# A hybrid decoder step on one core: the order of the attention loop, a wait in the FFN, and GpSimd as second asker for cache pages

## The edit

TensorE's order in a turn of the attention loop, the place of its wait for the last hidden tiles, VectorE's `prepare` and the askers for the pages are changed. GpSimd's load of the small weights has another wait, and `kk_norm`, `mla_sum_ready`, `omla_out` and `o_rows` count on semaphores that their engine shares with other events.

```diff
+NEAR = 12
@@ SyncE, samples 2 to 7
-                                page_table[0:1, b * JS:b * JS + JS], engines=(mybir.EngineType.SP,))
+                                page_table[0:1, b * JS:b * JS + NEAR], engines=(mybir.EngineType.SP,))
                             for j, page in enumerate(numbers):
-                                if b == 3 and j == 12:
-                                    sp.wait_ge(*signal("qlat_ready").at(H))
-                                    sp.sem_inc(signal("record_free").sem, 1)
@@ GpSimd
-                wait_apart(pool, signal("gu_loaded0").at(1))
+                wait_apart(pool, signal("gate_ready0").at(3))
                 signal("small_loaded").by(pool.dma_start(small[:], t["small"][layer]))
...
                 stored.by(pool.dma_start(t["o_shift"][layer], shift_out))
+                for b in range(2, NS):
+                    wait_apart(pool, signal("pv_ready").at(b - 3) if b > 3 else signal("proj_ready").at(18))
+                    if b == 3:
+                        wait_apart(pool, signal("qlat_ready").at(H))
+                    _, numbers = nc.values_load_multi_w_load_instructions(
+                        page_table[0:1, b * JS + NEAR:b * JS + JS], engines=(mybir.EngineType.Pool,))
+                    for j, page in enumerate(numbers):
+                        signal(f"past_far_loaded{b % RECORDS}").by(
+                            pool.dma_start(pages(b, 3)[:, j, :], t["pages"][layer, page]))
                 wait_apart(pool, signal("sv_tok_ready").at(1))
@@ TensorE, down loop
-                wait_apart(pe, *(signal(f"hidden_ready{u}").at((f + 1) * (KF // 2)) for u in range(2)))
                 with pe.Fori(0, KD // 2) as i:
...
                         for k in range(KF):
+                            if u == 0 and k == KF - 2:
+                                wait_apart(pe, *(signal(f"hidden_ready{w}").at((f + 1) * (KF // 2)) for w in range(2)))
                             last = mm(bank[4 + u][:, 0:NT], ring_b[:, u, k, :], hidden[:, k, :], k == 0, k == KF - 1)
@@ TensorE, scores(b)
-                    wait_apart(pe, signal(f"past_loaded{b % RECORDS}").at(JS * (b // RECORDS + 1)))
+                    early = JS if b % RECORDS < 2 else NEAR
+                    wait_apart(pe, signal(f"past_loaded{b % RECORDS}").at(early + NEAR * (b // RECORDS)))
+                    if b >= 2:
+                        far = (JS - NEAR) * (b // RECORDS + (b % RECORDS >= 2))
+                        wait_apart(pe, signal(f"past_far_loaded{b % RECORDS}").at(far))
@@ TensorE, a turn of the attention loop
                     if m < units:
                         prompt_scores(m)
+                    if 0 < m <= units:
+                        prompt_turn(m - 1)
                     if b >= 0:
                         turn(b)
                     if 0 < m <= units:
-                        prompt_turn(m - 1)
+                        prompt_values(m - 1)
                     if b >= 0:
                         values(b)
-                    if 0 < m <= units:
-                        prompt_values(m - 1)
@@ VectorE, ahead of the attention loop
                 sums(3)
+                dve.wait_ge(*signal("iclr_ready").at(1))
+                for j in range(NJ):
+                    ts(w1[:, j, :], iclr[:, j, :], -1.0, ALU.add, v("k_a", j), ALU.mult)
@@ VectorE, prepare(m)
                     if m == 3:
-                        dve.wait_ge(*signal("iclr_ready").at(1))
-                        for j in range(NJ):
-                            ts(w1[:, j, :], iclr[:, j, :], -1.0, ALU.add, v("k_a", j), ALU.mult)
+                        tt(flat(kk), flat(kk), flat(w2), ALU.mult)
                     if m == 4:
-                        tt(flat(kk), flat(kk), flat(w2), ALU.mult)
+                        stt(flat(kc), flat(w1), 1.0, flat(kc), ALU.add, ALU.mult)
                     if m == 5:
-                        stt(flat(kc), flat(w1), 1.0, flat(kc), ALU.add, ALU.mult)
                         dve.wait_ge(*signal("pv_ready").at(5))
```

More of the change, by code:

```diff
@@ L129 @@
     "tensor_milestones": "ckv_turned qs_ready snew_ready stats_turned weights_turned sv_turned so_turned gate_up gn_centred gn_variance gn_spread "
-                         "bonus_ready s_mixed omla_ready",
+                         "bonus_ready s_mixed omla_ready kk_norm mla_sum_ready",
     "vector_milestones": "cq_ready ckv_ready kr_ready qs_out s_gaps s_weights s_picked kk_raw logw_ready sv_ready state_ready so_ready so_out "
@@ L133 @@
                          "ms_prob_ready",
-    "scalar_milestones": "kk_squared kk_rooted decay_ready iclr_ready sv_decay sv_tok_ready s_shares gd_ready gate_out gn_squared gn_rooted ms_exp_ready",
+    "scalar_milestones": "kk_squared kk_rooted decay_ready iclr_ready sv_decay sv_tok_ready s_shares gd_ready gate_out gn_squared gn_rooted omla_out o_rows ms_exp_ready",
 }
```

## The computation

```python
h = rmsnorm(x, norm_ffn1[l])
x = x + 0.5 * swiglu_ffn(h, ffn1_w_gate[l], ffn1_w_up[l], ffn1_w_down[l])     # D_FF = 2816
h = rmsnorm(x, norm_mix[l])
proj = h @ w_in[l]                                  # RWKV-7 and MLA share the projection
o_rwkv, wkv_last = rwkv7_mix(p_rwkv, wkv0[l], ...)
q_lat, q_rope, c_kv, k_rope = mla_project(...)
o_lat = attend(l, q_lat, q_rope, c_kv, k_rope)      # prompt: causal; sample: 2048 past rows
x = x + concatenate([o_rwkv, o_mla]) @ w_out[l]
x = x + memory_cross_attend(rmsnorm(x, norm_cross[l]), mem_k[l], mem_v[l], w_q, w_o)
x = x + 0.5 * swiglu_ffn(rmsnorm(x, norm_ffn2[l]), ...)

def attend_sample(l, ql, qr, c, k):
    ckv_past = cache_ckv[l, page_table].reshape(Bd, past_len, KV_LORA)
    kr_past = cache_krope[l, page_table].reshape(Bd, past_len, QK_ROPE_DIM)
    return mla_attend_sample(ql, qr, c, k, ckv_past, kr_past)
```

## Where the time went without the edit

| | |
|---|---|
| median of 3 runs | 1814.57 us (1811.6 to 1826.82) |
| the profiled execution | 1815.21 us, span 1813.5 us |
| TensorE busy | 1735.4 us, 96% |
| VectorE busy | 629.1 us, 35% |
| ScalarE busy | 312.2 us, 17% |
| GpSimd busy | 86.9 us, 5% |
| TensorE on the chain that ended last | 91% |

### Profiler output for the unedited kernel

How to read it: one execution, slowest core, us unless ns; L and a number is a source line. 1 busy time by engine, 2 the same in 40 slices (tenths; PEclk the granted TensorE clock), 3 DMA queues, 4 the chain that set the end, 5 groups by cost and what they waited for, 6 DMA issues and landing times.

```text
span 1813.5 us, 30708 instructions
## 1 busy us (share of the span) xinstructions
PE 1735.4 (96%) x11774; PEld 1448.0 (80%) x11774; DVE 629.1 (35%) x1258; ACT 312.2 (17%) x624; POOL 86.9 (5%) x107
## 2 busy tenths in 40 slices
PE   7999999879999999999999999997799999999996
PEld 6888888558887888888788888875588878888885
DVE  3111226768581231111211111466686630311113
ACT  2111003442101311110011100034330032011100
POOL 0000000015001000000000000000240000000000
PEclk9999999999999999999999999999899999999998
DMA  6344643761267434443534346438503672444432
GB/s 241 141 143 179 211 151 120 201 195 72 101 231 282 160 116 142 159 167 132 185 118 159 141 175 224 140 111 226 183 28 147 241 292 96 155 144 141 177 127 87
DMA packets 70930, 291.92 MB, mean 161 GB/s; under 512 B 8242, under 2 KB 41203, under 8 KB 42147
## 3 DMA queue, kind: packets, MB, share of 16 engines
q1 hardware_dynamic: 63506, 241.36, 38.2%
q0 software_dynamic: 7168, 47.41, 6.9%
q10 hardware_dynamic: 144, 1.67, 0.2%
HBM read 281.81 MB, written 8.59 MB: 160 GB/s over the span
## 4 chain that ended last, share of the span: by engine, by line
PE 91%; DVE 4%; issue 2%; ACT 1%; POOL 1%; DMA 0%; DVEq 0%; POOLq 0%; SPq 0%; ACTq 0%
PE bank L378 87%; PE bank L888 2%; DVE arena L1539 1%; PE bank L381 1%; ACT arena L1279 1%; DVE arena L1554 1%; POOL arena L527 1%; DVE arena L1551 0%; DVE sq L1670 0%; POOL arena L533 0%; POOL arena L534 0%; DMA page_table<-in_page_table 0%; PE bank L877 0%; DVE small L1539 0%; DVE hT L1539 0%
## 5 line engine op out<-in xcount | busy, mean ns | idle before, releaser
L378 PE MATMUL bank<-hT,ring_a 128*128 128x264 f32 x2816 | 631.9, 388 | 12.5 <-DVE hT L1543 9.9
L378 PEld LDWEIGHTS bank<-hT,ring_a 128*128 128x128 f32 x2816 | 537.5, 191 | 105.5 <-DVE hT L1543 9.9
L378 PE MATMUL bank<-arena,ring_b 128*128 128x264 f32 x1408 | 314.3, 386 | 5.2 <-DVE arena L1603 5.2
L378 PEld LDWEIGHTS bank<-arena,ring_b 128*128 128x128 f32 x1408 | 267.2, 190 | 52.3 <-issue 6.8
L378 PE MATMUL bank<-arena 64*64 64x64 f32 (+6 forms) x3568 | 182.9, 265 | 16.3 <-DVE arena L1551 10.8
L378 PEld LDWEIGHTS bank<-arena 64*64 64x64 f32 (+3 forms) x3568 | 144.1, 132 | 49.6 <-issue 40.0
L378 PE MATMUL bank<-hT,ring_c 128*128 128x264 f32 x768 | 178.2, 392 | 0.0
L378 PE MATMUL bank<-arena,ring_c 128*128 128x264 f32 (+1 forms) x768 | 174.2, 385 | 1.4 <-ACT arena L1279 1.2
L378 PEld LDWEIGHTS bank<-hT,ring_c 128*128 128x128 f32 x768 | 147.0, 192 | 28.1 <-issue 2.1
L378 PEld LDWEIGHTS bank<-arena,ring_c 128*128 128x128 f32 x768 | 144.8, 190 | 28.9 <-issue 5.5
L1279 ACT ACTIVATE arena<-bank 128x512 f32<-128x512 f32 (+7 forms) x218 | 94.9, 435 | 257.2 <-PE bank L378 219.7
(11 more groups left out here) (150 smaller groups left out, 1047.1 us busy)
## 6 DMA issues: line engine op xcount, KB each, us to landing
ring_a<-in_ffn_gu SPq DMA_DIRECT2D x88, 1024.0 KB, 4.8
ring_c<-in_blocks SPq DMA_DIRECT2D x56, 1024.0 KB, 4.8
ring_b<-in_ffn_down SPq DMA_DIRECT2D x32, 1408.0 KB, 6.1
arena<-in_pages SPq DMA_DIRECT2D x128, 144.0 KB, 2.5
arena<-in_mem_k POOLq DMA_DIRECT2D x8, 1024.0 KB, 7.9
arena<-in_mem_v POOLq DMA_DIRECT2D x8, 1024.0 KB, 7.2
ring_c<-in_pages SPq DMA_DIRECT2D x48, 144.0 KB, 2.5
ring_a<-in_pages SPq DMA_DIRECT2D x48, 144.0 KB, 2.5
```

Of the source, the lines that this page charges most:

```text
L378: return nc.tensor.matmul(out, lhsT, rhs, start=start, stop=stop)
```

## Expected

TensorE was taken to bound the kernel, busy 96% of the span, with only its gaps to win. 5.2 us (down loop) plus 9.5 (attention loop), about 14 us, led to 1800 us; expected 1801 us, between 1790 and 1814.

## On the chip

The changed kernel took 1806.07 us (median of 15 runs, 1794.54 to 1818.73), the kernel before, timed beside it, 1816.99 us (15 runs). The two medians differ by 10.9 us. Ratios and comparisons at the same clock use fast runs alone, those within 1.5% of the fastest run of their kernel, while medians count every run. The profiled execution of the changed kernel took 1806.07 us, its span is 1804.5 us.

What follows compares the result with a forecast made beforehand.

Steps and rivals of the forecast that it cites:

- Main cause: the attention loop: Attention loop: the prompt's transposes and value products move ahead of the sample's, filling VectorE's row-maxima time; about 9.5 us.
- The size of a step: Attention loop: 0.8 us for each of six steps in each of two layers; VectorE limits the first, so no full 1.13.
- The down loop, 5.2 us: Between gate/up and down loops: the last-hidden-tile wait, moved behind twenty products not needing those tiles, vanishes; all 5.2 us go.
- together about nothing: VectorE: four scalings ahead of the attention loop delay its first step about 1 us; the sixth loses a 1.26 us operation.
- GpSimd's share buys nothing by itself; it may keep the pages ahead of a faster loop.: Attention loop's pages: SyncE, having asked for all, still waits 5.9 us for the seventh sample's values, so pages don't limit it.
- The later load of the small weights is off the path: GpSimd's small-weights load: asking for it later was claimed to be off the path; no time was given for it.
- The strongest way to the other side: Attention loop: GpSimd's pages land late, six samples in two layers each wait 3 us or more; gain lost, about 1837 us.

## Review

### Why the prediction came out as it did

The forecast was 1801 us (1790 to 1814), 14 us saved. Measured were 1806 us, with 16.5 us saved by the ratio of the runs and 10.9 us between the medians; 2.4 of the 5 us above the forecast lie in its start, a median of three runs (1814.57 us), where fifteen gave 1816.99. The direction and the main cause, TensorE's new order in the attention loop, were right; two smaller steps were not, and one term was missing.

Below, "at the same clock" means this: over 121 runs of the eight kernels timed, a run takes 15.5 us more for each hundredth by which TensorE's mean granted clock is lower, with a scatter of 1.6 us, and kernels are compared at one clock on that line. So measured, the whole change saves 20.1 us (19.1 to 21.0).

- **Main cause: the attention loop.** The forecast put the prompt's transposes and value products into the time in which VectorE makes the sample's row maxima, and took 9.5 us for it. The mechanism held: in the third turn the prompt's transposes now run ahead of TensorE's wait for the sample's exponentials, which is 0.99 us instead of 1.57, and over the whole span the wait for VectorE's copies fell from 15.4 to 6.8 us. From the first to the last sample's maximum the loop fell from 58.2 to 52.2 us in the first layer and from 60.2 to 53.2 in the second. With TensorE's old order alone put back into the changed kernel it took 58.0 us in either layer, and the time rose by 11.6 us (10.3 to 12.9). Of the 12.9 us that the two loops gave, 1.9 is only a first maximum that comes later, behind VectorE's moved scalings; from the last down eviction ahead of the loop to its last maximum 11.1 us are won. How much of it is the order's depends on the rest: with the new order alone put into the kernel before, the two loops gave 6.9 us and the time 8.7 us (7.5 to 9.8). The forecast of 9.5 us lies between what it gave alone and what its undoing cost.
- **The size of a step.** The forecast took 0.8 us for each of six steps in a layer. In the first layer the six distances between neighbouring maxima fell by 0.8 to 1.5 us, and the seventh grew by 0.6, with the clock at 0.62 and 0.52 from 381 to 385 us.
- **The down loop, 5.2 us.** The forecast was that TensorE's wait for the last hidden tiles vanishes when it stands behind the products that do not need them. Held: the line of 5.2 us is gone from TensorE's waits; with the wait put back alone it returned, and 6.2 us (4.8 to 7.5) of time with it.
- **VectorE's moved operations, "together about nothing".** The forecast set 1 us of delay ahead of the loop against 1.26 us won in its sixth step. Both came, 1.0 and 1.3 us, but they do not cancel: the delay of the first maximum is made good by the second, so that only the gain counts. With these operations alone put back, the kernel took 1.1 us more in the first layer and 1.3 in the second from the last down eviction to the last maximum, 1.8 us (0.4 to 3.2) in all. Small, but the step was wrong.
- **"GpSimd's share buys nothing by itself; it may keep the pages ahead of a faster loop."** The second half is what happened: with all pages asked for by SyncE, TensorE in the otherwise changed kernel waits 1.4 us for pages, and the kernel is 3.1 us (1.7 to 4.5) slower. The first half is not shown by a run of its own; it rests on the kernel before, where no wait of TensorE names a page and SyncE was 5.9 us ahead.
- **"The later load of the small weights is off the path": this step failed.** The load's data are not on the path, but its traffic was. Between the layers TensorE stood still for 2.62 us, and the trace named no releaser. The load filled the DMA engines to 97.9%, and a packet of instructions came through only as it ended; TensorE went on 2.7 to 2.9 us after the start of that packet in all eight kernels. With the early load put back alone the gap returned (2.33 us). The packet's queue does not tell for whose engine it is; that it is TensorE's rests on this fixed distance. The Trainium skill ("Runtime: NRT & Kernel Launch", section "Instruction fetch mechanics") says that a taken branch to a place outside the loaded pages must wait for a DMA fetch of that page before the engine goes on. The traces agree with it: the gap lies at the jump back to the start of the layer, and is 2.62 us under the load and none without it in the changed kernel, where the packet is under way 2.8 us ahead. The net worth of the later load is small, since TensorE now waits 0.9 us for the first FFN weights: 1.1 us (-0.3 to 2.4) when it was undone.
- **The granted clock was not in the sum.** In the traces the lead of the changed kernel was 20.4 us at the end of the second attention loop. Then, in its profiled execution, TensorE ran 24 us at half clock, busy throughout, and the lead fell to 6.6 us. The mean of the clock over the 15 runs of the changed kernel was 0.984, over 50 runs of the kernel before 0.986; at 15.5 us per hundredth that is 3 us, which takes the 20.1 us to about 17. In the profiled executions at a mean clock of 0.986 to 0.990 there was no such stretch of 24 us, in those at 0.983 and 0.984 there was one, behind the attention loop of the second layer, and in those at 0.972 and 0.975 (pages all by SyncE, and the down loop's wait put back) there were two, one in each layer. What makes such a stretch likelier is not settled, and no part of the change is shown to be its cause.

So the nearness of the forecast has some luck in it: at the same clock the change is worth 5 us more than the 14.7 that its sum adds up to, and the clock took about 3 us back. The strongest way to the other side that the forecast named, pages of GpSimd that land late and cost 3 us a sample, did not come: no wait of the changed kernel names a page.

### What to carry to other kernels

In a loop of several engines, look for independent work that stands behind the wait of the critical step, and put it in front; then look again at what supplies the loop, because its spare time was measured at the old pace. A gap of an engine for which the trace names no releaser, at the jump of a long loop, is worth a look at the DMA queues: here a large load held back instructions, though nobody waited for its data. Where runs of one kernel scatter, compare at the same granted clock before believing a difference of half a per cent.

### What the runs showed of the hardware

- A load of 1.79 MB asked for by GpSimd took the DMA engines to 97.9%, and an instruction packet of 16 KB started only as it ended; the first product of the new layer came 2.7 to 2.9 us after that packet's start, in all eight kernels. With the load asked for early TensorE had a gap of 2.3 to 2.6 us there (three kernels), with the load later 0.45 us or none (five).
- TensorE, busy in all of 24 us, was granted half the clock (0.50) in a stage that in another execution ran at 1.00. Runs of one and the same kernel at clock 0.988 to 0.990 took 1795 to 1798 us, at 0.981 to 0.983 1806 to 1811 us, and at 0.974 to 0.977 1816 to 1819 us. In the profiled executions of the eight kernels a mean clock of 0.986 to 0.990 went with no such stretch, 0.983 and 0.984 with one, 0.972 and 0.975 with two.
- With two engines asking, a page's median time from asking to landing was 3.4 us; with SyncE alone and the new order of the loop 2.5 us. GpSimd's asking took 0.54 us a page, SyncE's 0.33 to 0.35.
